# The edge between two blocks: keys projected in two token halves, rows turned between weight chunks, bias tiles read ready-made

## The diff under test

**Keys in two token halves.** TensorE projects tokens 0 to 255 over all four chunks, then tokens 256 to 511: 192 matmuls of 256 columns stand in place of 96 of 512. Row 0 is turned within the feed-forward's last product, row 1 after the gate, row 2 after the third chunk and row 3 after the fourth, into four banks of 2 x 256 columns that the second half takes again. The repeated turns are gone. Scale, shift and split go by half and by pair of banks: `h_affine_act`, `h_affine_dve`, `h_high_act`, `h_low_dve`. TensorE waits for the low parts (`x_lo`) of a pair before its chunk.

**Order on VectorE and ScalarE.** The keys' chunks are converted between the rows' ends, and the rows 2 and 3 end between the splits. The keys' chunks take buffers on in the ring of five.

**Bias.** `kernel()` lays out the bias tiles; GpSimd reads them (two transfers) when the keys' last chunk has been used. The padded table, its copies and transfers at the start, the product with the reversing matrix and the four copies out of PSUM are gone. The transfer of the rows to `d_x` is issued later.

```diff
@@ programs @@
-    raw_of = [i % NR for i in range(n_in2)] + [i % 3 for i in range(n_chunks - n_in2)]
-    half_of = [(i + 1) % NH for i in range(n_in2)] + [i % 3 for i in range(n_out2 - n_in2)] + [0, 1, 2, 0, 1, 3, 4, 2]
+    raw_of = [i % NR for i in range(n_in2 + 4)] + [i % 3 for i in range(4, n_chunks - n_in2)]
+    half_of = [(i + 1) % NH for i in range(n_in2)] + [(n_in2 + j + 4) % NH for j in range(4)]
+    half_of += [i % 3 for i in range(4, n_out2 - n_in2)] + [0, 1, 2, 0, 1, 3, 4, 2]
@@ start_act @@
-        e.dma_start(rp[:, 127:319], I["rel_rev"]).then_inc(*rel_in.up("rel"))
-        e.wait_ge(*start_v.at("rel"))
-        e.dma_start(d_rel, rp).then_inc(*rel_out.up("rel"))
@@ start_dve @@
-        e.wait_ge(*rel_in.at("rel"))
-        e.tensor_copy(rp[:, 0:127], rp[:, 127:128].broadcast_to([8, 127])).then_inc(*start_v.up())
-        e.tensor_copy(rp[:, 319:384], rp[:, 318:319].broadcast_to([8, 65])).then_inc(*start_v.up("rel"))
@@ down_pe, behind(t) @@
+            elif t:
+                h_turn_pe(e, 0)
@@ down_act @@
         xn_act(e, 0)
+        hi_to(e, n_in2 + 1)
+        square_act(e, 1)
         hi_to(e, n_in2 + 2)
-        square_act(e, 1)
-        square_act(e, 2)
-        for m in (0, 1, 3):
-            bias_act(e, m)
         xn_act(e, 1)
-        square_act(e, 3)
@@ down_dve @@
-            for t in range(2, 4):
-                row(t)
-                if t == 2:
-                    row_end(1)
-                else:
-                    bias_dve(e, 2)
-                    ada_gate_dve(e)
-                row_end(t)
+            row_end(1)
             lo_to(e, n_in2 + 1)
+            row(2)
+            lo_to(e, n_in2 + 2)
+            row_in(3)
+            ada_gate_dve(e)
+            h_low_dve(e, 0, 0)
+            norm_g_dve(e, XR[:, 3, :], n, 3, 2, GB[:, 0:1024], gb_in.at(n))
+            row_end(2)
+            h_low_dve(e, 0, 1)
+            row_end(3)
+            lo_to(e, n_in2 + 3)
             xn_dve(e, 2)
+            h_low_dve(e, 0, 2)
             xn_dve(e, 3)
+            h_low_dve(e, 0, 3)
+            lo_to(e, n_in2 + 4)
+            for j in range(4):
+                h_affine_dve(e, 1, 2 * j)
+                if j:
+                    h_low_dve(e, 1, j - 1)
+            h_low_dve(e, 1, 3)
             return
@@ h_rows_pe @@
+        ada_gate_pe(e)
+        h_turn_pe(e, 1)
+        n, i0 = ("in2", "k"), n_in2
...
+        for half in range(2):
+            cs = slice(256 * half, 256 * half + 256)
+            for c in range(4):
+                wh, wl = halves_of(i0 + c)
+                if half == 0:
+                    e.wait_ge(*w_lo.at(i0 + c))
+                e.wait_ge(*x_lo.at(("h2", half, c)))
...
+                if half == 0 and c >= 2:
+                    h_turn_pe(e, c)
@@ h_rows_act @@
+        for j in range(4):
+            h_affine_act(e, 0, 2 * j)
+            h_affine_act(e, 0, 2 * j + 1)
+            h_high_act(e, 0, j)
+            if j == 0:
+                hi_to(e, n_in2 + 3)
+            if j in (1, 2):
+                square_act(e, j + 1)
+        hi_to(e, n_in2 + 4)
         e.dma_start(d_x, XR[:, :, :].rearrange("p a b -> p (a b)")).then_inc(*spx.up("x"))
+        for j in range(4):
+            h_affine_act(e, 1, 2 * j + 1)
+            h_high_act(e, 1, j)
@@ mask_pool @@
-        e.wait_ge(*p2_a.at(("bias", 3)))
-        e.wait_ge(*p2_v.at(("bias", 2)))
+        e.wait_ge(*gemm.at(("used", n_in2 + 3)))
+        for i in range(2):
+            e.dma_start(VH[3 + i][:, :, :], I["bias_t"].rearrange("p (i a n) -> p i a n", i=2, a=2)[:, i]).then_inc(*bias_in.up(i))
+        e.wait_ge(*bias_in.at(1))
```

More of the change, by code:

```diff
@@ L1873, in programs @@
     va, sga = ktok, [L[0][:, 0:512], L[0][:, 512:1024], RAW[3][:, 0, :], RAW[3][:, 1, :]]
-    exch = SCR[:, 2600:2728]
     def bias(h, at, to):
         return flat(VH[3 + h // 4])[:, 256 * (h % 4) + at:256 * (h % 4) + to]
-    def h_rows_pe(e):
[L1880 to L1886, removed]
-        ada_gate_pe(e)
[L1888 to L1901, removed]
@@ new lines, in h_turn_pe @@
+    def h_turn_pe(e, t):
+        half = t // 2
+        if t % 2 == 0:
+            for j in range(4):
+                ps.take(("h", half, j))
+        e.wait_ge(*(rms_a if t < 2 else rms_v).at(("xn", t)))
+        for k in range(8):
+            if t % 2 == 0 and k % 2 == 0:
+                for w in ps.vacant(("h", half, k // 2)):
+                    e.wait_ge(*w)
+            r = e.transpose(h_bank(half, k // 2)[:, k % 2, 128 * (t % 2):128 * (t % 2) + 128], xn[:, t, 128 * k:128 * k + 128], ident)
+            if t % 2 and k % 2:
+                r.then_inc(*h_pe.up((half, k // 2)))
+        if t % 2:
+            ps.back(*[("h", half, j) for j in range(4)])
@@ new lines, in h_rows_pe @@
+    def h_rows_pe(e):
+        ada_gate_pe(e)
+        h_turn_pe(e, 1)
+        n, i0 = ("in2", "k"), n_in2
+        bs = [ps.take((n, m)) for m in range(4)]
+        for half in range(2):
[5 more added lines that the diff above has]
+                e.wait_ge(*x_lo.at(("h2", half, c)))
+                for m in range(4):
+                    if half == 0 and c == 0:
+                        for w in ps.vacant((n, m)):
+                            e.wait_ge(*w)
+                    ms = slice(128 * m, 128 * m + 128)
+                    for k in range(2):
+                        kt = 2 * c + k
+                        r = mm3(e, bs[m][:, cs], wh[:, k, ms], wl[:, k, ms], XH[:, kt, cs], XL[:, kt, cs], kt == 0, kt == 7)
+                    if half and c == 3:
+                        r.then_inc(*gemm.up((n, m), *[("used", i0 + c)] * (m == 3)))
+                if half and c < 3:
+                    r.then_inc(*gemm.up(("used", i0 + c)))
+                if half == 0 and c >= 2:
+                    h_turn_pe(e, c)
+        ps.back(*[(n, m) for m in range(4)])
@@ new lines, in h_pair, with h_affine_act @@
+    def h_pair(j):
+        return hs[j].rearrange("p (k n) -> p k n", k=2)
+    def h_affine_act(e, half, k):
+        j = k // 2
+        e.wait_ge(*h_pe.at((half, j)))
+        if half:
+            e.wait_ge(*x_lo.at(("h2", 0, j)))
+            e.wait_ge(*h_v.at(2 * j))
+        r = e.activation(h_pair(j)[:, k % 2, :], h_bank(half, j)[:, k % 2, :], ACT.Identity, scale=s1[:, k:k + 1], bias=mod[:, k:k + 1])
+        if half or k % 2:
+            r.then_inc(*ps.empties(("h", half, j), h_a, (half, k)))
+        else:
+            r.then_inc(*h_a.up((half, k)))
@@ new lines, in h_affine_dve, with h_high_act @@
+    def h_affine_dve(e, half, k):
+        j = k // 2
+        e.wait_ge(*h_pe.at((half, j)))
+        e.wait_ge(*x_lo.at(("h2", 0, j)))
+        e.tensor_scalar(h_pair(j)[:, k % 2, :], h_bank(half, j)[:, k % 2, :], s1[:, k:k + 1], mod[:, k:k + 1], ALU.mult,
+                        ALU.add).then_inc(*h_v.up(k))
+    def h_high_act(e, half, j):
+        e.wait_ge(*h_a.at((half, 2 * j + 1)))
+        e.activation(XH[:, 2 * j:2 * j + 2, 256 * half:256 * half + 256], h_pair(j), ACT.Copy).then_inc(*x_hi.up(("h2", half, j)))
@@ new lines, in h_low_dve @@
+    def h_low_dve(e, half, j):
+        o = slice(256 * half, 256 * half + 256)
+        e.wait_ge(*x_hi.at(("h2", half, j)))
+        e.tensor_tensor(XL[:, 2 * j:2 * j + 2, o], h_pair(j), XH[:, 2 * j:2 * j + 2, o].bitcast(F),
+                        ALU.subtract).then_inc(*x_lo.up(("h2", half, j)))
+    def h_rows_act(e):
+        e.wait_ge(*rms_v.at("s1"))
+        for j in range(4):
[7 more added lines that the diff above has]
+        hi_to(e, n_in2 + 4)
+        e.dma_start(d_x, XR[:, :, :].rearrange("p a b -> p (a b)")).then_inc(*spx.up("x"))
+        for j in range(4):
+            h_affine_act(e, 1, 2 * j + 1)
+            h_high_act(e, 1, j)
@@ L3226, in gpsimd @@
                     norm_pool(e, (name, l), t)
-                    if last and t != 1:
-                        rms_pool(e, max(t - 1, 0))
+                    if last and t < 2:
+                        rms_pool(e, t)
                 if last:
+                    rms_pool(e, 2)
                     rms_pool(e, 3)
```

79 lines of the change are left out of this document (17 added, 62 removed).

## The program it belongs to

```python
mod = c_act @ w_ada[l] + b_ada[l]
shift, scale, gate = jnp.split(mod, 3, axis=-1)
h = rms_norm(x, norm_g[l]) * (1.0 + scale[:, None, :]) + shift[:, None, :]
proj = h @ w_in[l]
...
dist = jnp.arange(CHUNK)[:, None] + pad - jnp.arange(BAND)[None, :]
rel_idx = jnp.clip(dist, -(CHUNK - 1), REL_CLIP) + (CHUNK - 1)
bias = rel_bias[:, rel_idx].astype(jnp.float32)
```

## The kernel as it stood

| what | value |
|---|---|
| median of 3 runs | 1732.53 us (1732.44 to 1733.27) |
| profiled execution, first to last instruction (span) | 1730.6 us |
| its own time beside the span | not given; the runs are 1.8 to 2.7 us longer than the span |
| TensorE busy | 1716.4 us (99%) |
| VectorE, ScalarE, GpSimd busy | 1124.8, 684.3, 176.6 us |
| matmuls | 11474 |

### Profiler output for the unedited kernel

One profiled execution on the slowest core, in us unless ns is written; L12 is line 12 of the kernel. 1 busy time (PEld: TensorE's weight loads), 2 busy tenths in 40 slices (PEclk: granted clock), 3 DMA queues, 4 the chain that ended last, 5 costly groups with the idle time before them and its releaser, 6 DMA issues.

```text
span 1730.6 us, 27760 instructions
## 1 busy us (share of the span) xinstructions
PE 1716.4 (99%) x11474; PEld 1439.7 (83%) x11474; DVE 1124.8 (65%) x1646; ACT 684.3 (40%) x1043; POOL 176.6 (10%) x224
## 2 busy tenths in 40 slices
PE   9999999999999999999999999999999999999998
PEld 8889988888888889888998888888888777787767
DVE  6467567444568795454746755567989585566784
ACT  6232452333335643213245233223555543344552
POOL 1102002100011112000210200001112000012000
PEclk9999999999999999999999999999999999999999
DMA  7796722953345858833393264455684422112412
GB/s 270 274 256 195 211 66 80 315 186 97 124 152 187 259 177 217 230 97 120 110 284 87 74 219 158 141 167 200 192 283 133 156 72 77 39 40 63 171 37 85
DMA packets 87580, 272.57 MB, mean 157 GB/s; under 512 B 8592, under 2 KB 8736, under 8 KB 86688
## 3 DMA queue, kind: packets, MB, share of 16 engines
q1 hardware_dynamic: 60288, 191.99, 33.1%
q0 software_dynamic: 25696, 73.56, 16.2%
q10 hardware_dynamic: 1472, 5.26, 0.8%
HBM read 255.82 MB, written 61.09 MB: 183 GB/s over the span
## 4 chain that ended last, share of the span: by engine, by line
PE 92%; DVE 5%; issue 1%; ACT 1%; POOL 0%; DMA 0%; SPq 0%; ACTq 0%; DVEq 0%
PE ps L354 28%; PE ps L356 27%; PE ps L355 27%; DVE WL L331 1%; PE ps L559 1%; PE ps L2660 1%; PE ps L2068 1%; PE ps L2680 1%; PE ps L2674 1%; PE ps L2819 0%; PE ps L2797 0%; PE ps L2694 0%; PE ps L1041 0%; DMA RAW<-ab_w_in 0%; PE ps L2080 0%
## 5 line engine op out<-in xcount | busy, mean ns | idle before, releaser
L331 DVE TENSOR_TENSOR WL<-RAW,WH 128x1024 fp32r<-128x1024 f32 x324 | 392.5, 1222 | 351.8 <-ACT WH L321 351.2
L321 ACT ACTIVATE WH<-RAW 128x1024 fp32r<-128x1024 f32 x324 | 340.6, 1059 | 537.2 <-PE ps L356 488.9
L354 PE MATMUL ps<-XH,WH 128*128 128x512 f32 (+1 forms) x1408 | 520.3, 370 | 1.5 <-DVE WL L331 1.2
L356 PE MATMUL ps<-XH,WL 128*128 128x512 f32 (+1 forms) x1408 | 514.3, 365 | 0.0
L355 PE MATMUL ps<-XL,WH 128*128 128x512 f32 (+1 forms) x1408 | 514.2, 365 | 0.0
L354 PEld LDWEIGHTS ps<-XH,WH 128*128 128x128 f32 x1408 | 265.6, 189 | 48.4 <-issue 4.6
L356 PEld LDWEIGHTS ps<-XH,WL 128*128 128x128 f32 x1408 | 265.6, 189 | 42.9
L355 PEld LDWEIGHTS ps<-XL,WH 128*128 128x128 f32 x1408 | 265.7, 189 | 40.7
L354 PE MATMUL ps<-WH,XH 128*128 128x512 f32 x680 | 271.9, 400 | 1.4 <-DVE WL L331 1.4
L356 PE MATMUL ps<-WH,XL 128*128 128x512 f32 x680 | 265.3, 390 | 0.0
L355 PE MATMUL ps<-WL,XH 128*128 128x512 f32 x680 | 265.0, 390 | 0.0
(11 more groups left out here) (428 smaller groups left out, 2137.3 us busy)
## 6 DMA issues: line engine op xcount, KB each, us to landing
RAW<-ffn_w_up SPq DMA_DIRECT2D x88, 512.0 KB, 3.9
weight_sums<-ffn_w_down POOLq DMA_DIRECT2D x12, 1536.0 KB, 18.3
RAW<-w_in SPq DMA_DIRECT2D x33, 512.0 KB, 3.8
RAW<-xa_wkv SPq DMA_DIRECT2D x32, 512.0 KB, 7.0
RAW<-weight_sums SPq DMA_DIRECT2D x32, 512.0 KB, 4.6
weight_sums<-ffn_w_down POOLq DMA_DIRECT2D x12, 1280.0 KB, 33.4
RAW<-c_w_in SPq DMA_DIRECT2D x24, 512.0 KB, 5.8
LATE<-w_ada SPq DMA_DIRECT2D x24, 512.0 KB, 4.8
```

The costliest lines, as they stand in the source:

```text
L321: e.activation(halves_of(i)[0][:, :, 0:w], raw(i)[:, :, 0:w], ACT.Copy).then_inc(*w_hi.up(i))
L331: e.tensor_tensor(wl[:, :, 0:w], raw(i)[:, :, 0:w], wh[:, :, 0:w].bitcast(F), ALU.subtract).then_inc(*w_lo.up(i))
L354: e.matmul(o, lh, rh, start=start, stop=False)
L356: return e.matmul(o, ll, rh, start=False, stop=stop)
```

## Measured

New time over old: 1.0044, so close to no change.

The changed kernel takes 1740.35 us in the median of 5 runs (1739.57 to 1741.92), the kernel before 1732.53 (1732.38 to 1733.32): a ratio of 1.0044, interval 1.0032 to 1.0055. It is 7.8 us slower; 4.9 were forecast. The profiled execution took 1740.55 us with a span of 1738.8.

A forecast was written before the change was run, and what follows sets the result against it. TensorE, busy 1716.4 of 1730.6 us, was taken as the bound. At the edge, 27.95 us of work plus 11.6 of waits make 39.55 against 34.67, so 1732.53 becomes 1737.4 us; range 1733.0 to 1741.5.

The forecast's parts named there:

- Work of 27.95 us: TensorE's work in the new edge: 23.04 us of key matmuls, 3.2 of row turns, 1.71 of gate.
- VectorE's standstill: Before the keys' first chunk's low part, VectorE idles over 4 us until ScalarE has converted that chunk into late-freed WH3.
- The rival that VectorE is not the limit: Ahead of the keys, VectorE's wait is shorter; 1735.3 us or less, no measurable change; chance 0.20.
- First key matmul: Start of the keys on TensorE, forecast at 1343.4 after 3.0 us of waiting for VectorE's first low part.
- Second half's wait: TensorE stands 2.15 us ahead of the keys' second half, for the 3.0 us chain from row 3's turns.
- Stage behind: TensorE stands 2.65 us after the last key matmul, because the next stage's chunk needs WH1, held until then.
- Parts at no cost: Removing the padded table, reading bias tiles through GpSimd's queue and issuing the rows' transfer later change no time.
- The rival on the wait's absence: At the edge all turns and conversions come in time, only 27.95 us of work remain; 1725.8 us; chance 0.07.
- the sum: At the edge, 27.95 us of work and 11.6 of waits make 39.55 against 34.67, 4.9 us more.
- the rival on the clock: TensorE's clock halves in the wait before the keys; 1739.0 us, up to 1742 with more falls; chance 0.25.
- the prediction's own signs: Profile checks at the edge, among them PEclk still at nine; key matmuls 0.2 us or more apart would refute it.
- A second term: In the keys' first half TensorE waits 0.5 and 0.75 us for VectorE's second and third low parts.

The follow-up runs named there:

- Experiment 2: Changed kernel with the keys' four chunks in buffers WH0 to WH3 instead of WH3, WH4, WH0, WH1; 1734.50 us, ratio 1.001 to the kernel before.
- Experiment 6: Changed kernel with rows 2 and 3 both turned behind the third chunk of the first half; 1738.28 us, ratio 1.0031 to the kernel before.
- Experiment 1: Changed kernel with only the keys' fourth chunk moved one buffer further, to WH2; 1738.87 us, ratio 1.0046 to the kernel before.
- experiment 7: Kernel before with ready-made bias tiles only, without padded table, bias product and copies; 1732.76 us, ratio 1.0 to the kernel before.
- experiment 4: Changed kernel with repeated turns filling TensorE's waits ahead of the keys only (19 and 30 times); 1739.05 us, ratio 1.0037 to the kernel before.
- experiment 10: Changed kernel with keys in WH0 to WH3, rows 2 and 3 turned together, row 1 ahead of the gate, ten repeated turns; 1730.30 us.
- experiment 5: Changed kernel with repeated turns only behind row 3's turns (18 times); 1740.26 us, ratio 1.0043 to the kernel before.
- experiments 3: Changed kernel with repeated turns both ahead of the keys (19 and 30 times) and behind row 3's (18 times); 1739.43 us, ratio 1.0039.

## Review

### Why the prediction was right, and where a size was off

**Direction and mechanism held.** The times below count from the feed-forward's end.

- *Work of 27.95 us*: at full clock the key matmuls lie 0.120 us apart and a row's turns take 0.79 us, as taken.
- *VectorE's standstill*: over 4 us forecast, 4.34 found, behind ScalarE's conversion. Experiment 2 took it away and won 3.3 us ahead of the first key matmul. The rival that VectorE is not the limit is out: the first key matmul starts 0.09 us after VectorE's low part and 1.72 us after ScalarE's split.
- *First key matmul*: forecast 8.05 us after the end, found 8.00. The unseen 256-wide scale and shift was put at 0.5 us and took that.
- *Second half's wait*: from the start of row 3's turns to the second half 2.95 forecast (turns of 0.80 and a wait of 2.15), found 1361.55 less 1358.46, 3.09. The bracket's 2.05 is shorter because it counts from the end of the last result. Experiment 6 removed the wait.
- *Stage behind*: 2.65 forecast from the end of the last slot, found 1377.27 less 1374.64, 2.63. Experiment 1 removed it.
- *Parts at no cost*: the bias part, alone, moved nothing that shows beside the fall of the clock that came with it. The rival on the wait's absence (1725.8) fell with experiment 7 and with every wait above.

**The term that failed is the clock.** The time lies in the stated range, but outside the 1735.8 to 1739.0 that the sum allows for itself and where the rival on the clock puts it, 1739.0 to 1742. Two of the prediction's own signs went against the forecast: PEclk has a slice at eight, and key matmuls lie 0.2 us or more apart in two stretches, which it names as showing it wrong. So the range held because it had been drawn wide enough for a fall, not because the sum had one. The prediction left the full level in the sum and put the fall at a chance of 0.25. It happened, together with the forecast's waits, and twice. The rival priced a key matmul at 0.24 us, measured 0.213. Its working said that part of the first fall lies inside VectorE's waits; it was all but 0.22 us. The second fall cost 1.49. The prediction named the page of the Trainium skill that speaks for it ("TensorE: Matmul & The Clock Gate", section "HAM oscillation — how this bites in real kernels": a kernel whose matmuls wait for transfers falls to the lower clock at every such wait). The changed kernel's trace agrees in that both falls come with waits, of 1.97 and 2.05 us, here for other engines; but the wait of 2.05 us brought no fall where the first had been prevented (experiment 4).

**A second term was short.** In the first half VectorE was late by 0.5 and 0.75 us in the sum. At full clock (experiment 4), counted from slot to slot as the sum does (2.88 us a chunk), the waits are 0.53 and 1.26; the brackets, from the end of results, have 0.30 and 1.05. Behind the third chunk's low part VectorE waits 0.44 us for GpSimd's root for row 2, which the sum had as ready. GpSimd's L1844 took 1.41 us there; the same step took 0.55 in the earlier trace rows.

**The balance.** The sum had 39.55 us against 34.67. Experiment 4's edge, with no fall, is 39.57 and row 0's 0.79: 40.36, 0.8 us more than the sum; 0.54 of it lies between the second and the third low part, 0.14 in the second half's wait. The falls add 1.71: 42.07, which is 7.40 more than the 34.67 of before. The profiled span rose by 8.2: the feed-forward ended 0.65 us later than row 0's turns explain, and 0.15 lies behind the edge. The 0.65 is not shown to come from the edit: the end varies from 1335.27 to 1336.72 between the changed kernel's variants, which do not differ before it (1337.71 in experiment 10, whose clock fell at the start), and with the same start experiment 7 ended it at 1334.33.

**What stays open**: what decides that the clock falls. A wait of 2.05 us is followed by a fall in the changed kernel and not in experiment 4, and the mean clocks differ between executions of one kernel.

### What to carry to other kernels

When work is moved to other buffers of a ring, look up who holds the new ones, until when, and what is queued behind the instruction that will wait: here two buffers with late holders cost 5.5 us of edge, on an engine that was busy for 65% of the span. Work that is taken off the busiest engine is worth nothing where it lay beside a chain of other engines: 3.43 us of matmul went, and the time stayed. Price a slower clock only after its cover: half speed in front of a late engine was free (experiment 5), and a fall without a wait to hide in cost 1.5 us.

### What was not expected of the hardware

- The kernel before holds the clock over its edge (1.00 from 1338.00 to 1346.00); with the bias product taken out it fell (0.50 from 1344.00 to 1346.50), and 18 turns took 3.29 us instead of 2.05.
- Repeated turns held it in the profiled executions of experiments 3 and 4 (1.00 throughout). Ten of them, put ahead of the gate's one-column matmuls, did not in the profiled execution of experiment 10 (0.50 from 1343.00 to 1346.00); five of its eleven executions have a mean of 1.000.
- A fall that was prevented took a later one with it: in the profiled execution of experiment 4, with the first stretch filled, the second half ran at 1.00 behind an unfilled wait of 2.05 us.
